# A two-layer hybrid backbone: the attention branch's first product ahead of the turns of y, the glu in banks 4 to 7

## The diff under test

The weight unit of pa 0 comes ahead of that of the glu; TensorE runs pa 0 right after the readout, ahead of the turns of y; the glu's product writes banks 4 to 7, and ScalarE reads it there. The wait for the glu's result (`s_ready`) stands ahead of pb 0, as before.

```diff
-        rows(("glu", l), a["w_glu"][l], 0, 4, 0, 512)
         for nb in range(2):
             rows(("pa", l, nb), a["w_branch_attn"][l], 0, 4, nb * 512, 512)
+            if nb == 0:
+                rows(("glu", l), a["w_glu"][l], 0, 4, 0, 512)
             rows(("pb", l, nb), a["w_branch_ssm"][l], 0, 4, nb * 512, 512)
...
-                    banks.begin(pe, key, f)
+                    banks.begin(pe, key, 4 + f)
...
-                        ins = mm3(bank(f)[:, c0:N], lambda x, q: w[q][:, k, f * P:(f + 1) * P],
+                        ins = mm3(bank(4 + f)[:, c0:N], lambda x, q: w[q][:, k, f * P:(f + 1) * P],
...
-            def merge(l):
+            def branch(l, name, src, nb):
...
+                    banks.begin(pe, key, b)
+                    for k in range(4):
+                        ins = mm3(bank(b)[:, c0:N], lambda x, q: w[q][:, k, f * P:(f + 1) * P],
+                                  lambda x, q: src[:, x, k, c0:N], k == 0, k == 3)
...
+            def first_branch(l):
+
                 for t in toks(l):
                     banks.released(pe, ("o", l, t))
...
+                branch(l, "pa", OT, 0)
+
+            def merge(l):
+                pe.wait_ge(s_ready, 4 * (l + 1))
+                branch(l, "pb", STR, 0)
+                branch(l, "pa", OT, 1)
+                branch(l, "pb", STR, 1)
...
                 ssm_out(l)
+                first_branch(l)
                 glu(l)
                 merge(l)
...
-                    banks.release(nc.scalar.activation(SGT[:, f % 2, c0:N], banks_t[f][:, c0:N], ACT.Sigmoid,
+                    banks.release(nc.scalar.activation(SGT[:, f % 2, c0:N], banks_t[4 + f][:, c0:N], ACT.Sigmoid,
```

More of the change, by code:

```diff
@@ L797, in glu @@
                         banks.end_unit(ins, key, U[("glu", l)])
-            def merge(l):
+            def branch(l, name, src, nb):
                 c0 = 0 if l == 0 else CTX
+                w = unit((name, l, nb))
+                for f in range(4):
+                    key = (name, l, nb, f)
+                    b = f if name == "pa" else 4 + f
+                    banks.begin(pe, key, b)
+                    for k in range(4):
+                        ins = mm3(bank(b)[:, c0:N], lambda x, q: w[q][:, k, f * P:(f + 1) * P],
+                                  lambda x, q: src[:, x, k, c0:N], k == 0, k == 3)
+                    if f < 3:
+                        banks.end(ins, key)
+                    else:
+                        banks.end_unit(ins, key, U[(name, l, nb)])
+            def first_branch(l):
                 for t in toks(l):
                     banks.released(pe, ("o", l, t))
[L803 to L818, removed]
+                branch(l, "pa", OT, 0)
[4 more added lines that the diff above has]
+                branch(l, "pb", STR, 1)
                 pe.wait_ge(m_ready, 8 * (l + 1))
```

## The program it belongs to

```python
def _glu(y, w, b):
    g = jax.nn.gelu(y)
    return g * jax.nn.sigmoid(g @ w + b)

def _merge(o_attn, y_ssm, g_attn, g_ssm, w_pa, w_pb, w_o):
    m = jax.nn.sigmoid(g_attn) * (o_attn @ w_pa) + jax.nn.sigmoid(g_ssm) * (y_ssm @ w_pb)
    return m @ w_o
# per layer (last layer: latent tokens only)
    s_l = _glu(y_l, w_glu[l], b_glu[l])
    m_l = _merge(o_l, s_l, ga_l, gb_l, w_branch_attn[l], w_branch_ssm[l], w_out[l])
```

## Where the time went without the edit

| | before |
|---|---|
| median of three runs | 2447.03 us |
| the profiled execution, its own time | 2443.61 us |
| its span | 2441.8 us |
| TensorE (PE) busy | 2109.3 us (86%) |
| VectorE (DVE) busy | 1617.1 us (66%) |
| ScalarE (ACT) busy | 1151.5 us (47%) |
| GpSimd (POOL) busy | 336.6 us (14%) |
| mean granted TensorE clock | 0.912 |

### Its profile

One profiled execution on the slowest core, in us unless ns is written; L12 is line 12 of the kernel. 1 busy time (PEld: TensorE's weight loads), 2 busy tenths in 40 slices (PEclk: granted clock), 3 DMA queues, 4 the chain that ended last, 5 costly groups with the idle time before them and its releaser, 6 DMA issues.

```text
span 2441.8 us, 29475 instructions
## 1 busy us (share of the span) xinstructions
PE 2109.3 (86%) x10959; PEld 1703.5 (70%) x10959; DVE 1617.1 (66%) x1815; ACT 1151.5 (47%) x1126; POOL 336.6 (14%) x385
## 2 busy tenths in 40 slices
PE   4979976686998999588846769999999999999995
PEld 1757745575877787475835658888888888888884
DVE  3474275255345534746563558988898898989886
ACT  2123242324211222322422337777777777777775
POOL 2024932110200000020972100000000000000000
PEclk6989978797999999788978869999999999999997
DMA  8566302351822223137404639999999999999993
GB/s 267 190 213 207 116 1 27 112 190 52 249 79 86 87 87 103 70 122 278 137 3 77 233 103 387 371 387 368 390 367 393 363 395 364 395 366 395 366 392 137
DMA packets 248711, 544.76 MB, mean 223 GB/s; under 512 B 13896, under 2 KB 62880, under 8 KB 248480
## 3 DMA queue, kind: packets, MB, share of 16 engines
q1 hardware_dynamic: 226848, 485.59, 55.8%
q0 software_dynamic: 10224, 34.36, 4.9%
q10 hardware_dynamic: 11552, 23.64, 2.6%
HBM read 519.38 MB, written 27.30 MB: 224 GB/s over the span
## 4 chain that ended last, share of the span: by engine, by line
PE 73%; DVE 10%; DMA 5%; POOL 4%; ACT 4%; issue 3%; SPq 1%; ACTq 0%; DVEq 0%; POOLq 0%
PE bank L461 63%; DMA raw<-in_w_mod 2%; PE bank L493 2%; ACT split L1034 1%; POOL ssm_state L2153 1%; DVE split L1431 1%; PE bank L723 1%; PE bank L918 1%; POOL scan_tmp L2148 1%; POOL scan_tmp L2149 1%; DMA chunk_mats<-lag_blocks 1%; POOL scan_tmp L2151 1%; PE bank L673 1%; DVE norm_tmp L1598 1%; DVE YA L1855 1%
## 5 line engine op out<-in xcount | busy, mean ns | idle before, releaser
L1431 DVE TENSOR_TENSOR split<-raw,split 128x2048 fp32r<-128x2048 f32 x221 | 513.2, 2330 | 333.0 <-ACT split L1034 331.0
L461 PE MATMUL bank<-split,block_in 128*128 128x512 f32 x2688 | 635.8, 393 | 2.3 <-DVE block_in L1436 2.3
L461 PEld LDWEIGHTS bank<-split,block_in 128*128 128x128 f32 x2688 | 500.4, 188 | 108.3 <-issue 3.2
L1034 ACT ACTIVATE split<-raw 128x2048 fp32r<-128x2048 f32 x221 | 423.1, 1916 | 241.9 <-PE bank L461 233.3
L461 PE MATMUL bank<-HT,split 128*128 128x512 f32 (+1 forms) x1824 | 382.5, 372 | 7.4 <-DVE HT L1436 3.7
L461 PEld LDWEIGHTS bank<-HT,split 128*128 128x128 f32 x1824 | 322.0, 192 | 65.6 <-DVE HT L1436 4.1
L461 PE MATMUL bank<-split,block_hidden 128*128 128x512 f32 x1344 | 314.9, 390 | 0.0
L461 PEld LDWEIGHTS bank<-split,block_hidden 128*128 128x128 f32 x1344 | 251.3, 188 | 52.6 <-DVE split L1431 0.2
L461 PE MATMUL bank<-split,HT 128*128 128x512 f32 (+1 forms) x816 | 178.2, 381 | 29.9 <-DVE HT L1436 25.0
L461 PEld LDWEIGHTS bank<-split,HT 128*128 128x128 f32 x816 | 147.0, 200 | 63.2 <-DVE HT L1436 26.0
L461 PE MATMUL bank<-split,hidden 128*128 128x512 f32 x528 | 130.9, 406 | 16.1 <-DVE YA L1886 15.3
(11 more groups left out here) (342 smaller groups left out, 2305.4 us busy)
## 6 DMA issues: line engine op xcount, KB each, us to landing
raw<-in_w_exp_up SPq DMA_DIRECT2D x56, 1024.0 KB, 9.1
raw<-in_w_mod SPq DMA_DIRECT2D x48, 1024.0 KB, 6.7
raw<-in_w_exp_down SPq DMA_DIRECT2D x48, 1024.0 KB, 7.4
raw<-in_w_exp_gate SPq DMA_DIRECT2D x40, 1024.0 KB, 7.7
raw<-in_w_in SPq DMA_DIRECT2D x26, 1024.0 KB, 5.5
exp_small<-in_w_exp_gate SPq DMA_DIRECT2D x24, 1024.0 KB, 7.7
exp_tok<-in_w_exp_gate SPq DMA_DIRECT2D x24, 1024.0 KB, 8.2
exp_x<-in_w_exp_up SPq DMA_DIRECT2D x24, 1024.0 KB, 7.7
```

Of the source, the lines that this page charges most:

```text
L461: ins = nc.tensor.matmul(outp, lhs(x, w), rhs(x, w), start=start and j == 0, stop=stop and j == 2)
L1034: nc.scalar.activation(split[:, slot, 0, :], src, ACT.Copy).then_inc(w_round, 1)
L1431: V_.tensor_tensor(split[:, slot, 1, :], src, split[:, slot, 0, :].bitcast(F), ALU.subtract).then_inc(w_split, 1)
```

## A guess before measuring

Layer 0 was taken as bound by TensorE idling during y's transfer, layer 1's first merge by a weight split; 6 + 1.5 + 2.3 + 0.7, about 10.5 us saved, gave 2436.5 us, likely 2430 to 2443.

## On the chip

Change in run time: -0.34%.

| | before | after |
|---|---|---|
| median (16 runs each) | 2449.22 us | 2442.57 us |
| ratio to before, 95% interval | | 0.9966 (0.9954 to 0.9978) |
| the profiled execution, its own time | 2443.61 us | 2435.37 us |
| its span | 2441.8 us | 2433.6 us |

The ratio, which rests on all the runs, puts the saving at 8.3 us of 2449.22 us, with an interval of 5.4 to 11.3 us; the two medians alone differ by 6.7 us. The two spans differ by 8.2 us. The first 450 us of the program, which the change doesn't touch but for one load, vary by several us between executions (y's store starts between 444.7 and 453.7 us in the six profiles of this study). So stages are compared by their lengths, counted from the start of y's store to the first matmul of the output product: "the merge stage". It ends in layer 0 before and after the change at

A forecast was written before the change was run, and what follows sets the result against it.

The forecast's parts named there:

- the product leaves the path: Layer 0: the first attention product, 48 matmuls and 11.5 us, runs inside y's 13.5 us transfer through memory.
- the hole it leaves behind the glu product: Layer 0, after the last glu matmul: about eight dependent steps at 0.70 us leave TensorE waiting 5.6 us.
- less what the hole costs: Layer 0: unsized deduction for the new hole from the 1.5 us clock gain of a busy TensorE.
- The clock term: Layer 0 glu product: starts cold, losing 2.5 us; TensorE busy through most of y's transfer regains about 1.5 us.
- Layer 1: First merge at 1356.8 us instead of 1359.13, after 3.4 us hole and 1.4 us matmuls: 2.3 saved, perhaps 1 clock.
- paced by gate loads: Layer 1, behind the first merge: the merges stay paced by gate loads as before; no size given.
- The strongest way to the other side: Hole after glu exceeds 12 us, clock falling, two weight splits ahead of glu's VectorE steps: about 2452 us.

## Afterwards

### Why the prediction was right in its sum and not in each of its terms

The change made the kernel 8.3 us faster (ratio 0.9966, 0.9954 to 0.9978), against a forecast of 10.5 us; the measured median of 2442.57 us lies just inside the range of 2430 to 2443 us. The forecast started from 2447.03 us, the median of three runs; sixteen runs before the change have a median of 2449.22 us. The main cause is the one forecast: the attention branch's first product, 10.9 us of TensorE's path, now runs while y goes through memory. With that product alone moved behind the turns of y, and all else as changed, the kernel took 0.9991 of the time before (0.9976 to 1.0006), so without the overlap there is no gain that can be told from noise. The overlap needs the earlier weight load that comes with the new order: with the overlap kept, but the weight of the second attention product loaded as late as before the change, the kernel took 0.9995 of the time before (0.9983 to 1.0006).

From the start of y's store to the first output matmul the profiled stage went from 85.4 to 78.2 us in layer 0, and from 57.7 to 56.7 us in layer 1, 8.2 us together. Layer 0 term by term (a minus is time saved):

| term, layer 0 | forecast, us | measured, us |
|---|---|---|
| the product leaves the path | -11.5 | -10.9 |
| the hole it leaves behind the glu product | +5.6 | +5.6 |
| the glu product by its clock (13.33 to 13.60, to the next start or the hole) | -1.5 | +0.3 |
| the first SSM product by its clock (10.88 to 12.41, start to start) | "less what the hole costs" | +1.5 |
| y's way through memory (13.56 to 11.11, start of the store to the first turn) | 0 | -2.5 |
| turns of y and the glu's input (7.5 to 6.2) | 0 | -1.3 |
| sum | -7.4 | -7.2 |

- The product was priced at 11.5 us, the mean of a stretch of matmuls that holds the slower glu product; at the full clock it had taken 10.9 us.
- The hole was sized right. Eight dependent steps of 0.70 us were counted as 5.6 us, and TensorE stood idle 5.60 us. The eight steps are three on ScalarE and five on VectorE, of 0.53 to 0.70 us, where the forecast had two and six. That the hole lies on the path was shown by feeding the first SSM product with data that was ready: the stage in layer 0 fell by a further 6.2 us, the hole and most of the cold product behind it.
- The clock term failed. The step said that a TensorE busy through the transfer gets back 1.5 us of the glu product. It was busy, at a granted clock of 1.00, and the turns behind it did run faster (2.24 us of busy time in place of 3.77). But then it waited 3.73 us for the glu's input, and the glu product took 13.60 us at a mean clock of 0.81, as before. The hole did the same to the next product, 12.58 us in place of 11.04. The term came out as 1.8 us lost, and still 0.5 us lost if the 1.3 us of faster turns is set against it; the sum had counted the 1.5 us in full, with nothing off for the hole. With extra matmuls in these two waits the clock stayed at 1.00, both products took 11.2 us, and the two stages were 6.8 us shorter than with the change; the whole kernel ran at 0.9942 of the time before (0.9912 to 0.9972), an interval that overlaps the change's.
- What made up for it was not forecast, and that it nearly cancelled the miss in the clock is luck: y's transfer itself became 2.5 us shorter and the turns behind it 1.3 us. The new order of weights loads one of them earlier, so that one load of 1 MB stands beside y's store and not two. With TensorE idle in the transfer (the attention product behind the turns), store and load of y still took 11.3 us; with that one weight load put back beside y's store they took 12.4 us. The Trainium skill, page "DMA: Bandwidth & Descriptors", section "Issuing engines are not separate DMA queues", says that DMAs started by different engines run on the same 16 DMA engines and interleave. The trace agrees: the weight is issued by SyncE and y by ScalarE, and with one load more the transfer took 12.4 us in place of 11.0.
- Layer 1 was mis-sized, 3.0 us forecast and 1.0 measured. The step let the first merge wait for 3.4 us of hole and twelve matmuls of 1.4 us in all. The hole was 3.63 us, but the twelve matmuls behind it took 2.94 us, at a granted clock of 0.52, and the glu product gave nothing back (7.60 us before, 7.76 after) where the sum had 0.7 us for the clock. From the end of the first merge on the stage is paced by gate loads, as forecast (29.8 us before, 30.0 after). With extra matmuls in TensorE's waits layer 1's stage fell by a further 3.2 us, to 53.5 us.
- The strongest way to the other side, a hole of over 12 us with two weight splits ahead of the glu's own steps, did not come about with the change, where both splits ran under the glu product. A milder form of it did when the weight of the second attention product was loaded as late as before the change: in layer 1 one rounding and one split stood ahead of the glu's steps, and the hole grew from 3.63 to 6.76 us.

Open is why y's transfer took 12.4 and not the 13.5 us of before when the weight load was put back beside it; each figure is from one profile. Before the change the second of the two loads was issued 4.8 us ahead of y's store, with the load put back 6.0 us ahead; no run tests whether that is the reason.

### What to carry to other kernels

A product moved into a wait leaves a hole where it stood, if it had covered another chain there: count the dependent steps of that chain from the trace (here eight, 5.60 us in all), and the net gain is the difference. In this kernel TensorE's clock went by the wait right ahead of each product, not by how busy the engine had been a few us earlier: price it so. And when work moves in a fixed order of weight loads, look at which loads now stand beside a transfer on the path, and which splits stand ahead of the steps that something waits for.

### What the hardware showed unexpectedly

- After more than 11 us of matmuls at a granted clock of 1.00, the 16 turns of y and a wait of 3.73 us were enough for the next 48 matmuls to take 13.60 us (mean clock 0.81) in place of 11.04. The two levels are 1.2 and 2.4 GHz; before the change, the stretch in which TensorE only turned y was granted 0.50, the lower one. Waits of 0.52 and 0.63 us left it at 1.00.
- 36 matmuls whose results nobody reads, in layer 0, and 42 in layer 1, shortened the two stages by 6.8 us against the change, each read from one profile: work in a wait paid for itself through the clock of what followed.
